# Down sweeps of a Winograd-style matmul: steps grouped two and two around each change of sweep, and the weight sums moved with them

**Profile.** How to read it: one execution, slowest core, us unless ns; L and a number is a source line. 1 busy time by engine, 2 the same in 40 slices (tenths; PEclk the granted TensorE clock), 3 DMA queues, 4 the chain that set the end, 5 groups by cost and what they waited for, 6 DMA issues and landing times.

```text
span 1956.7 us, 24786 instructions
## 1 busy us (share of the span) xinstructions
PE 1936.8 (99%) x9052; PEld 1598.6 (82%) x9052; DVE 1389.6 (71%) x2019; ACT 951.7 (49%) x1543; POOL 344.4 (18%) x238
## 2 busy tenths in 40 slices
PE   8999999999999999999999999999999999999999
PEld 8988667887888888888888888788788888888887
DVE  5288895589777777798985244548977677779885
ACT  6243675645554555544455522334655554554443
POOL 0022100353222232000121000126222322200000
PEclk9999999999999999999999999999999999999999
DMA  5121000412532323585714211151343223267663
GB/s 177 26 44 42 29 17 9 153 54 76 172 96 69 94 70 92 183 295 166 238 61 143 72 44 33 44 161 33 97 156 92 78 84 91 72 205 274 182 221 124
DMA packets 214064, 213.79 MB, mean 109 GB/s; under 512 B 33472, under 2 KB 148672, under 8 KB 213952
## 3 DMA queue, kind: packets, MB, share of 16 engines
q1 hardware_dynamic: 213808, 212.11, 34.7%
q10 hardware_dynamic: 144, 0.21, 0.0%
HBM read 170.86 MB, written 41.42 MB: 108 GB/s over the span
## 4 chain that ended last, share of the span: by engine, by line
PE 94%; DVE 3%; DMA 1%; ACT 1%; issue 1%; SPq 0%; DVEq 0%; ACTq 0%
PE bank L939 21%; PE bank L940 21%; PE bank L941 21%; PE bank L695 6%; PE bank L697 6%; PE bank L696 6%; PE bank L797 1%; PE bank L798 1%; PE bank L799 1%; PE bank L880 1%; PE bank L755 1%; PE bank L757 1%; PE bank L756 1%; PE bank L861 1%; PE bank L848 1%; DMA s_kept<-down_w 1%
## 5 line engine op out<-in xcount | busy, mean ns | idle before, releaser
L939 PE MATMUL bank<-bh,spl 128*128 128x512 f32 x1064 | 414.5, 390 | 3.0 <-DVE spl L1662 3.0
L940 PE MATMUL bank<-bl,spl 128*128 128x512 f32 x1064 | 414.0, 389 | 0.0
L941 PE MATMUL bank<-bh,spl 128*128 128x512 f32 x1064 | 413.9, 389 | 0.0
L939 PEld LDWEIGHTS bank<-bh,spl 128*128 128x128 f32 x1064 | 199.7, 188 | 46.7 <-issue 4.2
L941 PEld LDWEIGHTS bank<-bh,spl 128*128 128x128 f32 x1064 | 199.7, 188 | 41.4
L940 PEld LDWEIGHTS bank<-bl,spl 128*128 128x128 f32 x1064 | 199.7, 188 | 41.2
L939 PE MATMUL bank<-down_ring 128*128 128x512 f32 x528 | 205.8, 390 | 1.4 <-DVE x L2156 1.2
L941 PE MATMUL bank<-down_ring 128*128 128x512 f32 x528 | 205.4, 389 | 0.0
L940 PE MATMUL bank<-down_ring 128*128 128x512 f32 x528 | 205.4, 389 | 0.0
L1527 ACT ACTIVATE down_ring<-down_w 128x512 fp32r<-128x512 f32 x154 | 97.1, 631 | 217.3 <-PE bank L941 195.5
L1662 DVE TENSOR_TENSOR spl<-raw,spl 128x512 fp32r<-128x512 f32 x138 | 107.3, 780 | 127.7 <-ACT spl L1347 127.5
(11 more groups left out here) (242 smaller groups left out, 4104.9 us busy)
## 6 DMA issues: line engine op xcount, KB each, us to landing
raw<-w_up SPq DMA_DIRECT2D x88, 512.0 KB, 5.4
down_w<-w_down SPq DMA_DIRECT2D x66, 512.0 KB, 4.5
hidden_kept<-hidden SPq DMA_DIRECT2D x88, 256.0 KB, 2.3
down_w<-w_down SPq DMA_DIRECT2D x66, 256.0 KB, 4.4
hid_one<-hidden_kept SPq DMA_DIRECT2D x22, 512.0 KB, 6.7
hid_two<-hidden_kept SPq DMA_DIRECT2D x22, 512.0 KB, 7.8
x_kept<-x SPq DMA_DIRECT2D x16, 512.0 KB, 6.9
x<-x_kept SPq DMA_DIRECT2D x16, 512.0 KB, 8.7
```

What stands on the lines that cost most here:

```text
L939: mm(out, wh, ah, start=first, stop=False, skip_group_check=True)
L940: mm(out, wh, al, start=False, stop=False, skip_group_check=True)
L941: return mm(out, wl, ah, start=False, stop=last, skip_group_check=True)
```

**Timings so far.**

| | us |
|---|---|
| median of 3 runs | 1959.22 (1958.63 to 1961.05) |
| profiled execution, its own time | 1958.5 |
| its span | 1956.7 |
| PE busy | 1936.8 |
| DVE busy | 1389.6 |
| ACT busy | 951.7 |

**Computes.**

```python
def conv_gated_ffn(h, w_up, conv_w, conv_b, w_down):
    a = h @ w_up                                  # 1024 -> 5632
    a = depthwise_conv(a, conv_w) + conv_b        # width 3
    gate, val = jnp.split(a, 2, axis=-1)
    return (jax.nn.silu(gate) * val) @ w_down     # 2816 -> 1024
...
x = x + conv_gated_ffn(rmsnorm(x, ffn_norm_g[i]), ...)
```

**Change tried.**

`sweep_order` is rewritten. The last two pairs of SW1 and of SW2, and the first two of SW2 and of SW3, run as S, S, A, A in place of S, A, S, A. The first three pairs of SW1 are grouped as before, and the end of SW3 and all of SW4 stay. Four sums move in VectorE's queue with it: `s_one_two(0)` and `(1)` to after the last two ACC steps of SW1, `s_one_two(10)` to after A8 of SW2, `s_three_four(1)` to after A10 of SW2. The rest keep their rule, one pair ahead behind the SIDE step. No instruction is added or removed.

```diff
     if w == SW1:
-        head = [(SW1, SIDE, k) for k in range(3)] + [(SW1, ACC, k) for k in range(3)]
-        return head + [(SW1, part, k) for k in range(3, NPAIR) for part in (SIDE, ACC)]
+        return group(0, 3) + single(3, NPAIR - 2) + group(NPAIR - 2, 2)
+    if w == SW2:
+        return group(0, 2) + single(2, NPAIR - 2) + group(NPAIR - 2, 2)
     if w == SW3:
-        return [(SW3, part, k) for k in range(NPAIR - 1) for part in (SIDE, ACC)] \
-            + [(SW3, ACC, NPAIR - 1), (SW3, SIDE, NPAIR - 1)]
-    if w == SW4:
-        return [(SW4, ACC, k) for k in range(NPAIR)]
-    return [(w, part, k) for k in range(NPAIR) for part in (SIDE, ACC)]
+        return group(0, 2) + single(2, NPAIR - 1) + [(SW3, ACC, NPAIR - 1), (SW3, SIDE, NPAIR - 1)]
+    return [(SW4, ACC, k) for k in range(NPAIR)]
...
                     if w == SW1 and part == ACC:
                         for k in T_AFTER[p]:
                             t_one_three(k)
-                        if p == NPAIR - 2:
-                            s_one_two(0)
+                        if p >= NPAIR - 2:
+                            s_one_two(p - (NPAIR - 2))
                     if w == SW2 and part == SIDE:
                         t_two(p)
-                        if p < NPAIR - 1:
+                        if 1 <= p < NPAIR - 2:
                             s_one_two(p + 1)
-                        else:
+                        if p == NPAIR - 1:
                             s_three_four(0)
-                    if w == SW3 and part == SIDE and p < NPAIR - 1:
+                    if w == SW2 and part == ACC and p == NPAIR - 3:
+                        s_one_two(NPAIR - 1)
+                    if w == SW2 and part == ACC and p == NPAIR - 1:
+                        s_three_four(1)
+                    if w == SW3 and part == SIDE and 1 <= p < NPAIR - 1:
                         s_three_four(p + 1)
```

More of the change, by code:

```diff
@@ L108, in sweep_order, with group, single @@
 def sweep_order(w):
+    def group(first, n):
+        return [(w, part, first + k) for part in (SIDE, ACC) for k in range(n)]
+    def single(first, end):
+        return [(w, part, k) for k in range(first, end) for part in (SIDE, ACC)]
     if w == SW1:
-        head = [(SW1, SIDE, k) for k in range(3)] + [(SW1, ACC, k) for k in range(3)]
-        return head + [(SW1, part, k) for k in range(3, NPAIR) for part in (SIDE, ACC)]
+        return group(0, 3) + single(3, NPAIR - 2) + group(NPAIR - 2, 2)
+    if w == SW2:
+        return group(0, 2) + single(2, NPAIR - 2) + group(NPAIR - 2, 2)
     if w == SW3:
-        return [(SW3, part, k) for k in range(NPAIR - 1) for part in (SIDE, ACC)] \
-            + [(SW3, ACC, NPAIR - 1), (SW3, SIDE, NPAIR - 1)]
-    if w == SW4:
-        return [(SW4, ACC, k) for k in range(NPAIR)]
-    return [(w, part, k) for k in range(NPAIR) for part in (SIDE, ACC)]
+        return group(0, 2) + single(2, NPAIR - 1) + [(SW3, ACC, NPAIR - 1), (SW3, SIDE, NPAIR - 1)]
+    return [(SW4, ACC, k) for k in range(NPAIR)]
 STEPS = tuple(e for w in range(4) for e in sweep_order(w))
```

**Outcome.** Run time stayed within half a per cent, up by 0.3%.

The changed kernel takes 1965.8 us, the median of 8 runs (1964.61 to 1967.07), against 1959.93 for the kernel before (8 runs, 1958.63 to 1961.05). The ratio is 1.003, interval [1.0021, 1.0039]: 5.9 us slower, by more than a measurement of this kernel leaves open. Forecast were 1964.4 us and +5.2.

What follows compares the result with a forecast made beforehand. PE, busy 1936.8 of 1956.7 us, was taken as the bound, with 2.44 us of waits to win. A loss of 2.6 us per layer, +5.2 on 1958.5, gave 1963.7 profiled, 1964.4 as median; range 1960.0 to 1967.5.

Steps and rivals of the forecast that it cites:

- What bounds it: Whole kernel: PE busy 1936.8 of 1956.7 us; its waits at the changes of sweep, 2.44 us, are all the change can remove.
- Part 1: SW1 to SW2: additions get more room, so the wait at A0 of SW2 goes, 0.81 us won, margin 1.1.
- Part 2: SyncE's queue: F15 moves from 874.64 to 880.9, and from F16 (886.8) on the queue is 3.3 us later.
- Part 3: SW2 to SW3: late fills make PE wait at S0' (1.6 us) and A0' (1.65); layer 0 loses 2.6 us.
- rival (3): SW2 to SW3: more than counted, A9, S0' and A0' all wait, 1 to 1.5 us more per layer, 1967; 0.07 with (4).
- (1): SyncE's queue recovers, so the kernel is not slower; 1956.8 us if all 2.44 us are won; chance 0.11.
- (2): Half the loss: F24 comes 1 to 2.7 us late, 0 to 1.7 us lost per layer, 1959.2 to 1962.7; chance 0.22.
- (4): First stalls, at A0 of SW2, stay because VectorE, not the order, is late: 1966 us; 0.07 together with (3).
- The landing of K: SyncE's queue: a 256 KB keep_sum takes 4.96 us to land by the trace, against the skill's estimate of 2.6.
- The sum: Both layers: 2 x 2.6 = +5.2 us, giving 1963.7 profiled and 1964.4 us for the median.

Runs made afterwards that it cites:

- e3: The changed kernel with each keep_sum issued one fill earlier: 1955.90 us, 3.7 below the kernel before, ratio 0.9982.
- e6: The kernel before, with only F15 (a fill's first issue) made to wait one step longer, for lo(A1): 1972.68 us, +12.4 to the kernel before.
- e7: The changed kernel with one DMA moved, K1 (the keep_sum of pair 1) issued ahead of F15: 1962.12 us, +1.8 to the kernel before.
- e4: The kernel before with each keep_sum issued one fill earlier: 1958.71 us, -0.9 to the kernel before, ratio 0.9993.
- e1: Half the change on the kernel before, only SW1 to SW2 grouped, SW2 to SW3 as before: 1968.13 us, +8.5 to the kernel before.
- e5: The changed kernel with `s_three_four(1)` put back behind lo(S0'): 1969.58 us, +9.3 to the kernel before.
- e8: The changed kernel as it is, timed again on the chip of three other runs: 1966.85 us, +6.5 to the kernel before.
- e2: Half the change on the kernel before, only SW2 to SW3 grouped, SW1 to SW2 as before: 1959.38 us, -0.3, ratio 1.0000.

**Why the prediction was right.**

**What bounds it.** Right: the whole effect is waits of PE at the two changes of sweep (in layer 1 one step ahead of the second as well), 2.44 us before, none in e3.

**Part 1.** Right: no wait at A0 of SW2 in either layer. The second set of additions starts at 880.41, 880.8 was computed, from a start of the sweeps 0.36 earlier.

**Part 2, F15 and F16.** Right in mechanism and in layer 0 in size: F15 at 880.5 (880.9), F16 at 886.5 (886.8). e6 and e7 show that this lateness alone makes the loss. The pitch of 5.93 was a little short: F16 to F22 are six in 36.1 us, 6.02 each, so F24 came at 936.19 and not at 936.0 less the 0.36. The 4.9 us from F to the landing of a fill of SW2 stood in no row and was short as well: VectorE's wait for F21 (issued at 916.45) ended at 921.93, 5.5 us after. That half microsecond was covered, as was the idle time behind it, 3.5 us where 3.4 was computed. In layer 1 the landing of K1, taken as 4.96, was 6.4:

```profile
1810.30 0.44 SPq L584 DMA_DIRECT2D s_kept<-down_w  x1
1816.68 0.38 SPq L573 DMA_DIRECT2D down_w<-w_down  x1
```

**Part 3.** Right in order: VectorE's four idle stretches, then the waits at S0' and A0' and short ones behind them. A0' started at 946.32, where 946.05 - 0.36 was computed, so layer 0 lost 3.3 us where 2.6 were summed. Layer 1 lost 4.9: counted from the sweeps' start its F16 comes 1.6 us later than layer 0's, 1.3 of it by the landing of K1, and A9's half microsecond of cover was used up. That is rival (3), which came true in one layer. Both errors are in one term, the time that a `keep_sum` takes to land.

**Rivals.** (1), the queue recovers, didn't come by itself; e3 brought it about by hand, and the time fell by 2.3 us in the sweeps and 3.7 by the medians, with its 2.44 inside the interval. (2), F24 late by 1 to 2.7 us, is out, since it was 3.9 us late in layer 0 and 5.4 in layer 1. (4) is out, since no step waits at A0 of SW2.

**The landing of K.** The prediction's paragraph on it draws on the Trainium skill's "DMA: Bandwidth & Descriptors", section on the anatomy of one DMA, which gives 2.6 us for 256 KB as an estimate. That section's fit is for DMAs that GpSimd issues, and these are issued by SyncE. "The trace differs" was half the answer: the 4.96 us were measured right behind the 768 KB of a fill. With 2.7 us or more to the fill ahead, e4's took 2.0 to 2.5 us in 19 of 20 cases, near that estimate. What the estimate leaves out here is, as far as e4 shows it, the fill that is still under way in front of the DMA. Right behind a fill most took 4.9 to 5.7 us, the longest 6.7.

**The sum** of +5.2 against 5.9 and, on the other chip, 6.5 is short by the landing times. That it came so near is in part luck. It was worked out from the profile of the kernel before, and against that profile the sweeps lost 8.2 us, 3.0 more than summed; the medians hide 2.0 of it, because the two profiled executions lie on either side of theirs. Untested stays why one landing takes 6.4 or 6.7 us and others 5.0. The DMA rows show one thing beside it: the six landings between F15 and F22 that took 5.7 us or more, over all traces with a `keep_sum` 0.5 us behind its fill, each had a DMA of instructions (about 20 KB, on a queue of its own) in the stretch from 0.9 us before its issue to its landing. So had nine landings of 4.8 to 5.4 us, so it doesn't settle the matter.

**What to carry to other kernels.**

Before a step is moved, read the waits of the DMA queue as one reads those of an engine: where an in-order queue waits for its own last DMA and its pitch for an item is longer than PE's, one late issue is not caught up while that lasts, and the price appears far from the edit. Take the landing out of the pitch (issue the store one item ahead of the wait for it, and so not right behind a fill) before or together with the change of order. The change alone was a loss of 5.9 us, the mend alone next to nothing, both together a gain of 3.7.

**What the runs showed of the hardware.**

TensorE's clock fell within one stage of a kernel that otherwise runs at the full level, 2.4 GHz, from end to end. In e1, layer 1, PE stood still for 3.6 us before one step and 2.0 us before the next; after that the granted clock was 0.57 on the mean of 4 us, the lower level for most of them:

```profile
1865.00:1869.00 4.00, 0.43 (x2) 0.01 (x2) 3.76 (x6) 2.19 (x4) 0.00 (x0) 1.00 0.43 96
1869.00:1874.00 5.00, 3.00 (x12) 2.16 (x12) 4.81 (x8) 0.62 (x2) 0.00 (x0) 1.00 0.54 195
1874.00:1878.00 4.00, 3.97 (x11) 3.17 (x12) 4.00 (x8) 0.53 (x2) 0.00 (x0) 0.57 0.88 286
```

It also fell behind waits of 2.7 and 2.85 us in e5 (with waits of 0.8 and 0.4 two steps ahead of them) and of 4.7 and 5.1 in e6. It did not behind the 1.75 of the changed kernel, nor in e1's layer 0 behind 1.67 and then 2.28. Where the same waits stood in larger pieces (e5 against e8), the kernel was 2.7 us slower.

VectorE operations of 0.68 us took up to 1.77 while GpSimd ran an addition. In e2 PE's wait named above stands behind such an operation. First GpSimd, then VectorE, then PE in time:

```profile
945.50 1.35 POOL L2312 TENSOR_TENSOR sumsq<-sumsq,squares 128x512 f32<-128x512 f32 x1 [4.53 <-ACT squares L1324]
```

```profile
945.04 0.68 DVE L1666 TENSOR_TENSOR down_ring<-down_w,down_ring 128x512 fp32r<-128x512 f32 x1
945.64 1.77 DVE L1666 TENSOR_TENSOR down_ring<-hid_two,down_ring 128x512 fp32r<-128x512 f32 x1
```

```profile
947.46 0.50 PE L943 MATMUL bank<-down_ring 128*128 128x512 f32 x1 [0.98 <-DVE down_ring L1666]
```

That the one caused the other wasn't tried; they were only seen side by side.

A store of 256 KB on SyncE's queue landed 5.0 us (median) after its issue in the kernel before, where most are issued 0.5 us behind a fill of 768 KB or 1 MB, and 2.1 us (median) in e4, where in 20 of 22 cases the queue had issued nothing for 2.7 us or more.
